# Sixteen merge sigmoid tiles per layer computed behind the gates and passed through DRAM

**Trace summary.** How to read it: one execution, slowest core, us unless ns; L and a number is a source line. 1 busy time by engine, 2 the same in 40 slices (tenths; PEclk the granted TensorE clock), 3 DMA queues, 4 the chain that set the end, 5 groups by cost and what they waited for, 6 DMA issues and landing times.

```text
span 1501.6 us, 21097 instructions; the slowest of 8 cores (1472.7 to 1501.6 us)
## 1 busy us (share of the span) xinstructions
PE 1158.9 (77%) x7648; PEld 639.4 (43%) x7648; DVE 967.8 (64%) x1421; ACT 668.6 (45%) x1148; POOL 126.2 (8%) x175
## 2 busy tenths in 40 slices
PE   0336897179766769999799599818877688999995
PEld 0116743144434534444344485405433454444442
DVE  5989799925445678896746567985444663235456
ACT  2366652426565653332136455444555553222242
POOL 2910002200000020000000000000000000000000
PEclk9757999589986559999988678959988557999998
DMA  9994549951303102548747936701132100359214
GB/s 170 197 145 134 143 124 134 145 99 25 36 17 52 38 1 43 92 89 173 145 84 138 223 56 128 78 11 57 25 39 39 33 15 0 43 91 216 30 57 168
DMA packets 172181, 132.69 MB, mean 88 GB/s; under 512 B 52720, under 2 KB 145456, under 8 KB 171056
## 3 DMA queue, kind: packets, MB, share of 16 engines
q1 hardware_dynamic: 85520, 90.35, 25.4%
q0 software_dynamic: 86560, 41.00, 23.6%
HBM read 132.76 MB, written 39.55 MB: 115 GB/s over the span
## 4 chain that ended last, share of the span: by engine, by line
PE 54%; DVE 24%; ACT 10%; issue 6%; DMA 5%; SPq 0%; DVEq 0%; ACTq 0%
PE ps L1787 13%; PE ps L1851 8%; PE ps L1789 6%; PE ps L1392 4%; PE ps L1101 4%; PE ps L1385 4%; DVE T L1191 3%; DVE T L1193 3%; PE ps L1332 2%; DMA tb_bt<-stg 2%; PE ps L1049 2%; ACT hT L790 1%; DMA xs_scr<-xo 1%; DVE T L1192 1%; DVE E L1222 1%
## 5 line engine op out<-in xcount | busy, mean ns | idle before, releaser
L1787 PE MATMUL ps<-hT,wbf 128*128 128x512 bf16 x1024 | 246.0, 384 | 15.1 <-DVE tAb L1821 7.9
L1805 ACT ACTIVATE sg<-ps 128x512 f32<-128x512 f32 x128 | 76.4, 597 | 252.2 <-PE ps L1789 248.7
L1787 PEld LDWEIGHTS ps<-hT,wbf 128*128 128x128 bf16 x1024 | 99.2, 99 | 136.8 <-issue 25.0
L1851 PE MATMUL ps<-mg,wbf 128*128 128x512 bf16 x512 | 125.7, 412 | 4.7 <-DVE mg L1822 4.7
L1255 PE MATMUL ps<-hT,wbf 128*128 128x512 bf16 x512 | 112.6, 381 | 0.0
L502 POOL DMA_DIRECT2D wbf<-w_in x42 | 37.1, 884 | 771.6 <-PE ps L1789 323.1
L1817 DVE TENSOR_TENSOR mg<-sg,ps 128x512 bf16<-128x512 f32 x64 | 43.9, 686 | 79.8 <-ACT sg L1805 78.6
L1891 DVE SCALAR_TENSOR_TENSOR xo<-ps,gate_l,xo 128x512 f32<-128x512 f32 x64 | 46.9, 748 | 60.4 <-PE ps L1851 60.3
L1851 PEld LDWEIGHTS ps<-mg,wbf 128*128 128x128 bf16 x512 | 53.2, 104 | 76.0 <-issue 44.2
L1821 DVE TENSOR_TENSOR tAb<-sg,ps 128x512 f32<-128x512 f32 x64 | 44.0, 687 | 63.5 <-ACT sg L1805 62.6
L1101 PE MATMUL ps<-wbf,hT 128*128 128x256 bf16 x512 | 69.1, 303 | 16.9 <-ACT hT L1906 9.8
(11 more groups left out here) (257 smaller groups left out, 2183.1 us busy)
## 6 DMA issues: line engine op xcount, KB each, us to landing
wbf<-w_in POOLq DMA_DIRECT2D x32, 512.0 KB, 8.3
wbf<-w_mod POOLq DMA_DIRECT2D x24, 512.0 KB, 22.4
xt<-x SPq DMA_DIRECT2D x4, 2048.0 KB, 41.8
tb_bt<-stg SPq DMA_DIRECT2D x32, 256.0 KB, 3.0
Bt<-tb_bt SPq DMA_DIRECT2D x8, 1024.0 KB, 8.9
GT<-tb_gt SPq DMA_DIRECT2D x16, 512.0 KB, 6.8
xo<-x SPq DMA_DIRECT2D x4, 2048.0 KB, 20.7
xs_scr<-xo SPq DMA_DIRECT2D x4, 2048.0 KB, 13.3
```

The costliest lines, as they stand in the source:

```text
L1787: pe.i.matmul(b1[:], wm[:, kt, oc2 * 128:(oc2 + 1) * 128], hTs(kt, tt * 512, 512), start=(kt == 0), stop=(kt == 7))
L1805: s_ma.inc(act.i.activation(SG[q % 2][:], PS[(q % 2) * 2][:], AF.Sigmoid), l, part, b, oc2, tt)
L1851: mm = pe.i.matmul(PS[q % 6][:], wv[oc // 2][:, kt, (oc % 2) * 128:(oc % 2 + 1) * 128], mg[:, kt * T + tt * 512: kt * T + (tt + 1) * 512], ...
```

**Timings so far.**

| what | value |
|---|---|
| median, lowest, highest of 3 runs | 1487.47, 1481.9, 1526.23 us |
| span of the profiled execution, slowest core (core 5) | 1501.6 us |
| spans of the 8 cores in it | 1472.7 to 1501.6 us |
| busy: TensorE, VectorE, ScalarE, GpSimd | 1158.9, 967.8, 668.6, 126.2 us |
| chain that ended last, by engine | PE 54%, DVE 24%, ACT 10%, issue 6%, DMA 5% |
| S5 chain on VectorE, first step to last state copied | about 208 to 299 us (layer 0), 917 to 1008 us (layer 1) |
| merge | 557 to 751 us (layer 0), 1251 to 1421 us (layer 1) |

**Computes.**

```python
mod = silu(cond) @ w_mod + b_mod                  # shift, scale, gate
h = rmsnorm(x, norm_g) * (1 + scale) + shift
proj = h @ w_in                                   # 4624 columns
u_a, gate_a, q, k, v, gate_b, g_low, m_a, m_b = split(proj)
y_a = s5_branch(u_a) * silu(gate_a)               # bidirectional complex scan
y_b = gla_branch(q, k, v, g_low) * silu(gate_b)   # chunked gated linear attention
merged = sigmoid(m_a) * (y_a @ w_pa) + sigmoid(m_b) * (y_b @ w_pb)
x = x + gate * (merged @ w_o)
```

**Patch.** Per layer, the first 16 of the 64 merge sigmoid tiles (the first two weight blocks of merge gate A) are computed right after the gate tiles, as tiles 32 to 47 of that stage. ScalarE writes each sigmoid as bf16 to one of four small buffers, and SyncE's queue stores it in DRAM (128 KB each). In the merge the first 16 tiles have only the 4 branch matmuls, with four PSUM banks in turn; their sigmoids are fetched from DRAM into six buffers. The weight blocks are ordered anew: in layer 0 the 16 remaining modulation blocks are spread among the gate tiles (4 after tile 15, 4 after 23, 4 after 31, 2 after 39, 2 after 47), with the two merge blocks between them. ScalarE's state copies are placed by new tile numbers, state 0 of layer 0 after tile 33 instead of 27. The table work of layer 1 in the merge of layer 0 is spread anew: 4 steps in the first 16 tiles, 0.9 of a step per tile afterwards.

```diff
+NM = 16
+    SG_D = [nc.dram_tensor("sg_d%d" % l, [128, NM * 512], BF16, kind="Internal") for l in range(DEPTH)]
...
+    LATE_MODS = [(0, b) for b in range(8, 12)] + [(1, b) for b in range(12)]
+    MODS_AFTER = {15: LATE_MODS[0:4], 23: LATE_MODS[4:8], 31: LATE_MODS[8:12], 39: LATE_MODS[12:14], 47: LATE_MODS[14:16]}
...
             wblk("ga", l, b, w_in_d, 8, 512 + b * 256, 256)
+        mods(l, 15)
         for b in range(2):
             wblk("gb", l, b, w_in_d, 8, 2048 + b * 256, 256)
-        if l + 1 < DEPTH:
-            for b in range(8, 12):
-                wblk("mod", l, b, w_mod_d, 8, b * 256, 256)
-            for b in range(12):
-                wblk("mod", l + 1, b, w_mod_d, 8, b * 256, 256)
+            mods(l, 23 + 8 * b)
+        for b in range(NM // 8):
+            wblk("m0", l, b, w_in_d, 8, 2576 + b * 256, 256)
+            mods(l, 39 + 8 * b)
...
+    def sp_sg_out(l):
+        for k in range(NM):
+            sp.wait_ge(s_sga, l, k)
+            s_sgs[k % 4].inc(sp.i.dma_start(out=SG_D[l].ap()[:, k * 512:(k + 1) * 512], in_=SGS[k % 4][:]), l, k)
+
+    def sp_sg_in(l):
+        for k in range(NM):
+            if k == 0:
+                sp.wait_ge(s_om, l, 0, 1, NTT - 1)
+                sp.wait_ge(s_sv, l, 1, "T", NT - 1, 1)
+            if k < 4:
+                sp.wait_ge(s_sgs[k], l, NM - 4 + k)
+            if k >= 6:
+                sp.wait_ge(s_mv, l, *MERGE[k - 6])
+            s_sgl[k % 6].inc(sp.i.dma_start(out=SGL[k % 6][:], in_=SG_D[l].ap()[:, k * 512:(k + 1) * 512]), l, k)
...
     def act_chain(l):
-        at = {27: [0], 28: [1], 30: [2], 31: list(range(3, 16))}
+        at = STATES_AT[l]
...
+        for k in range(NM):
+            act.wait_ge(s_sgm, l, k)
...
+            s_sga.inc(act.i.activation(SGS[k % 4][:], PS[(32 + k) % 6][:], AF.Sigmoid), l, k)
+            for i in at.get(32 + k, []):
+                state(i)
...
+    STATES_AT = [{33: [0], 34: [1], 36: [2], 37: [3], 39: [4], 40: [5], 42: [6], 43: [7], 45: [8], 46: [9], 47: list(range(10, 16))},
+                 {27: [0], 28: [1], 30: [2], 31: [3], 33: [4], 34: [5], 36: [6], 37: [7], 39: [8], 40: [9], 42: [10], 43: [11], 45: [12], 46: [13], 47: [14, 15]}]
...
     def pe_gates(l):
...
-        if l + 1 < DEPTH:
-            for b in range(8, 12):
-                pe_mod(l, b)
-            for b in range(12):
-                pe_mod(l + 1, b)
+            pe_mods_after(l, q)
+        for k in range(NM):
+            q = 32 + k
+            wv = pe_w("m0", l, k // 8)
+            if k < 6:
+                pe.wait_ge(s_gae, l, q - 6)
+            else:
+                pe.wait_ge(s_sga, l, k - 6)
+            for kt in range(8):
+                mm = pe.i.matmul(PS[q % 6][:], wv[:, kt, (k // 4 % 2) * 128:(k // 4 % 2 + 1) * 128], hTs(kt, k % 4 * 512, 512), start=(kt == 0), stop=(kt == 7))
+            s_sgm.inc(mm, l, k)
+            pe_mods_after(l, q)
...
     def steps_at(q):
-        return (q + 1) * 3 // 4
+        if q < NM:
+            return (q + 1) // 4
+        return NM // 4 + (q - NM + 1) * 9 // 10
...
     def pe_merge(l):
...
+            b1, b2 = PS[(q % 2) * 2], m_bank(q)
+            if q < NM:
+                if q >= 4:
+                    pe.wait_ge(s_mv, l, *MERGE[q - 4])
+            else:
+                wm = pe_w("m%d" % part, l, b)
                 pe.wait_ge(s_mv, l, *MERGE[q - 2])
-            for kt in range(8):
+            for kt in range(8 if q >= NM else 0):
                 pe.i.matmul(b1[:], wm[:, kt, ...], hTs(kt, tt * 512, 512), ...)
...
     def dve_merge(l, tab):
+            if q < NM:
+                dve.wait_ge(s_sgl[q % 6], l, q)
+                s_mv.inc(dve.on(dve.i.tensor_tensor(mg[:, o:o + 512], SGL[q % 6][:], ps2[:], ALU.mult), s_mm, l, part, b, oc2, tt), l, part, b, oc2, tt)
-            if l == 0 and q in (51, 56, 60):
-                dve_pos_wo({51: 0, 56: 1, 60: 2}[q])
+            if l == 0 and q in (52, 62):
+                dve_pos_wo({52: 0, 62: 1}[q])
```

More of the change, by code:

```diff
@@ L151, in build @@
     modr = Region(227968)("modr", 32, F32)
+    r = Region(224640)
+    SGS = [r("sgs%d" % i, 512, BF16) for i in range(3)]
+    SGS.append(Region(228096)("sgs3", 512, BF16))
     gate_l = keep("gate_l", 8, F32)
@@ L181, in build @@
     tab1_start = r.top
+    r = Region(151936)
+    SGL = [r("sgl%d" % i, 512, BF16) for i in range(6)]
+    assert r.top == tab1_start
+    r = Region(tab1_start)
     XO = [None] + [r("xo%d" % i, 8 * 512, F32) for i in range(1, NTT)]
@@ L410, in build @@
     s_ow = stream("o_w")
+    s_sgm = stream("sg_mm")
+    s_sga = stream("sg_a")
+    s_sgs = [stream("sg_st%d" % i, 16) for i in range(4)]
+    s_sgl = [stream("sg_ld%d" % i, 16) for i in range(6)]
     s_mm = stream("mg_mm")
@@ L424, in wblk, with mods @@
         blocks.append((name, l, i, w, kt, c0, n))
+    LATE_MODS = [(0, b) for b in range(8, 12)] + [(1, b) for b in range(12)]
+    MODS_AFTER = {15: LATE_MODS[0:4], 23: LATE_MODS[4:8], 31: LATE_MODS[8:12], 39: LATE_MODS[12:14], 47: LATE_MODS[14:16]}
+    def mods(l, q):
+        if l == 0:
+            for ll, b in MODS_AFTER.get(q, []):
+                wblk("mod", ll, b, w_mod_d, 8, b * 256, 256)
     for b in range(8):
@@ L448, in build @@
                 wblk("p%d" % part, l, b, wp, 4, b * 256, 256)
-                wblk("m%d" % part, l, b, w_in_d, 8, mcol + b * 256, 256)
+                if part == 1 or b >= NM // 8:
+                    wblk("m%d" % part, l, b, w_in_d, 8, mcol + b * 256, 256)
         for b in range(4):
@@ L485, in w_end @@
             return s_wom, (l, NTT - 1, i * 2 + 1)
+        if name == "m0" and i < NM // 8:
+            return s_sgm, (l, i * 8 + 7)
         return s_mm, (l, int(name[1]), i, 1, NTT - 1)
@@ L1242, in act_chain @@
                 state(i)
+        for k in range(NM):
+            act.wait_ge(s_sgm, l, k)
+            if k == 0:
+                act.wait_ge(s_tm, l, "Z", 7, 1)
+            if k >= 4:
+                act.wait_ge(s_sgs[k % 4], l, k - 4)
+            elif l == 1:
+                act.wait_ge(s_sgs[k % 4], 0, NM - 4 + k)
+            s_sga.inc(act.i.activation(SGS[k % 4][:], PS[(32 + k) % 6][:], AF.Sigmoid), l, k)
+            for i in at.get(32 + k, []):
+                state(i)
         if l + 1 < DEPTH:
             act_mod1()
+    STATES_AT = [{33: [0], 34: [1], 36: [2], 37: [3], 39: [4], 40: [5], 42: [6], 43: [7], 45: [8], 46: [9], 47: list(range(10, 16))},
+                 {27: [0], 28: [1], 30: [2], 31: [3], 33: [4], 34: [5], 36: [6], 37: [7], 39: [8], 40: [9], 42: [10], 43: [11], 45: [12], 46: [13], 47: [14, 15]}]
     def pe_gates(l):
@@ L1257, in pe_gates, with pe_mods_after @@
             pe_pieces(l, IN_G[l].get(q, []))
-        if l + 1 < DEPTH:
-            for b in range(8, 12):
-                pe_mod(l, b)
-            for b in range(12):
-                pe_mod(l + 1, b)
+            pe_mods_after(l, q)
[10 more added lines that the diff above has]
+            pe_mods_after(l, q)
+    def pe_mods_after(l, q):
+        if l == 0:
+            for ll, b in MODS_AFTER.get(q, []):
+                pe_mod(ll, b)
     def pe_y(l):
@@ L1276, in pe_y @@
                         else:
-                            pe.wait_ge(s_gae, l, 30 + p if p < 2 else 24 + p)
+                            pe.wait_ge(s_sga, l, NM - 6 + (p - NM - 26) % 6)
                     for gi in range(2):
@@ L1362, in act_gla_in @@
         act.wait_ge(s_so, l)
+        for i in range(4):
+            act.wait_ge(s_sgs[i], l, NM - 4 + i)
         for tt in range(NTT):
@@ L1769, in steps_at @@
     def steps_at(q):
-        return (q + 1) * 3 // 4
-    AFTER = {3: [("K0",)]}
+        if q < NM:
+            return (q + 1) // 4
+        return NM // 4 + (q - NM + 1) * 9 // 10
+    AFTER = {7: [("K0",)]}
     for n, (what, b) in enumerate([("B", b) for b in range(8)] + [("Z", b) for b in range(NG[1])]):
+        ready = min(q for q in range(64) if steps_at(q) >= 3 * n + 3)
         for i in range(2):
-            AFTER.setdefault(4 * n + 7 + 2 * i, []).append((what, b, i))
+            AFTER.setdefault(ready + 3 + 2 * i, []).append((what, b, i))
     def pe_merge(l):
@@ L1780, in pe_merge @@
         for q, (part, b, oc2, tt) in enumerate(MERGE):
-            wp, wm = pe_w("p%d" % part, l, b), pe_w("m%d" % part, l, b)
-            if q >= 2:
+            wp = pe_w("p%d" % part, l, b)
+            src = ya if part == 0 else yb
+            b1, b2 = PS[(q % 2) * 2], m_bank(q)
[4 more added lines that the diff above has]
+                wm = pe_w("m%d" % part, l, b)
                 pe.wait_ge(s_mv, l, *MERGE[q - 2])
-            src = ya if part == 0 else yb
-            b1, b2 = PS[(q % 2) * 2], PS[(q % 2) * 2 + 1]
-            for kt in range(8):
+            for kt in range(8 if q >= NM else 0):
                 pe.i.matmul(b1[:], wm[:, kt, oc2 * 128:(oc2 + 1) * 128], hTs(kt, tt * 512, 512), start=(kt == 0), stop=(kt == 7))
@@ L1796, in pe_merge, with m_bank @@
                         pe_pieces(1, [item])
```

(19 more changed lines are left out.)

**Effect.** The kernel now needs 1.5% less time.

| | before | after |
|---|---|---|
| median of 4 runs | 1484.68 us | 1466.39 us |
| ratio to the kernel before, 95% interval | | 0.9854 [0.9815, 0.9893] |
| spans of the 8 cores in the profiled execution | 1472.7 to 1501.6 us | 1446.5 to 1467.3 us |

The kernel is 1.5% faster, about 22 us by the ratio and 18 us by the medians. The medians take in every run, also one of each kernel in which some cores ran at a lower granted clock and which took 1526.23 and 1515.97 us; the ratio leaves such runs out. The profile's slowest core is core 5 before and core 1 after, so stages are compared by their median over the 8 cores. They are read from the first and last starts of the instructions that bound them. "Chain" runs from the first result of VectorE's first pass to the start of the last state copy.

A forecast was written before the change was run, and what follows sets the result against it. The prediction took the merge to be bound by TensorE, with VectorE becoming the limit in layer 0's merge and DMA saturated in its chain. Terms: -26 + 1 - 14 + 20 = -19 us, from 1487 to 1468 us, range 1446 to 1490.

The forecast's parts named there:

- The merge of layer 1: Merge of layer 1, bound by TensorE: 16 of 64 tiles (30.6 us) leave, 2 to 5 us lost to waits, gain about 26 us.
- 1 us charged in the chain: Chain of layer 1: moved matmuls nearly fit TensorE's idle windows of 12.9 and 20.0 us, cost 1 us.
- The merge of layer 0: Merge of layer 0: VectorE, busy 43.4 of 50 us, becomes the limit, so the gain is only 14 us.
- The chain of layer 0: Chain of layer 0, DMA saturated: state 0 waits for sigmoid tile 33, second pass ends near 320 instead of 297; 20 us lost.
- the sum by queued bytes alone: Chain of layer 0: from bytes queued ahead, state 0 was put at about 283 us instead of 260.
- A few us were forecast to come back after the chain: After the chain of layer 0: later transfers collide less, giving back a few us, counted within the 20 us lost.
- The sum, -19 us: Whole kernel: -26 + 1 - 14 + 20 = -19 us, from 1487 to 1468 us.

**Why the prediction held, and where its terms were off.**

The main cause of the gain is the merge of layer 1: with 16 of its 64 sigmoid tiles computed behind the gates it fell from 171.2 to 144.5 us, and the layer's S5 chain (the serial recurrence on VectorE) kept its 87.4 us, because TensorE had stood idle for 36 us behind that chain; 9.1 us of that idle time are left. With the change in layer 1 alone the kernel ran at 0.9804 of the time before; with the change in layer 0 alone at 1.005. The whole came to 0.9854, 1466.39 us against a forecast of 1468.

- **The merge of layer 1 was forecast to give 26 us, with 1 us charged in the chain.** It gave 26.7, and the chain lost nothing. TensorE was that stage's limit, so time fell nearly as TensorE's matmul time did (30.3 us).
- **The merge of layer 0 was forecast to give only 14 us, since VectorE would become the limit.** It gave 19.2 us. On core 1 TensorE's busy time in the stage fell from 180.6 of 191 us to 156.1 of 174 us, while VectorE's was 146.3 of 174 us, 84%: 48.6 of 50 us in the middle, but 38.9 of the last 59. By these shares VectorE was the limit only in part of the stage; no run took its table work out to show it. This term was 5 us too small.
- **The chain of layer 0 was forecast to lose 20 us net, because the copy of state 0 now stands behind sigmoid tile 33 and so behind the modulation blocks.** The mechanism is right. With the copies placed ahead of these tiles and nothing else changed, the chain went from 118.2 to 89.7 us; with seven eighths of the late modulation's bytes left out, to 100.4 us. The size was off: state 0 came 29.8 us later, not 23, and the chain lost 30.8 us. The term that was too small is the sum by queued bytes alone. Leaving out those bytes took back 17.2 us; 12.6 us of the delay stayed. What the sum left out is the compute that can start only when a block has landed: the block of gates 24 to 31 landed at 269 us on core 1, and its 16.5 us of matmuls, four modulation blocks and the first moved tiles came after it in series, up to 291.5 us. A part of the 16.5 us is the clock, granted at 0.76 from 265 to 285 us: in layer 1, at 1.00, 94 such matmuls took 20.0 us (965 to 985 us), so that 64 would take 13.6 us, an estimate. The sigmoid stores to DRAM added 7.5 us of waits for free buffers, mostly hidden behind the chain's own pace once it ran (the second pass took 41.5 us from state 0 on core 1 against 39.8).
- **A few us were forecast to come back after the chain, as transfers collide less.** 2.9 us did between y and merge: TensorE's wait for the load of the table GT, 1.8 to 5.3 us on the 8 cores before, fell to 0 to 0.9 us.
- **The sum, -19 us, met -18 by the medians and -22 by the ratio.** The stages that it names also add up to -18.0 us (-26.7 + 0 - 19.2 + 30.8 - 2.9). That is partly luck: the net loss at the chain of layer 0 was 8 us larger than forecast, the merge of layer 0 gave 5 us more and layer 1 nearly 2 us more. The stretch from the projection of layer 0 to layer 1's chain was 5.6 us shorter, but not by the change: in the profile before, two cores ran there at a granted clock of 0.81 and took 165.0 and 167.6 us where two others, at 1.00, took 145.1 and 145.5, and with layer 0 left as before the stretch took 145.5 us.

The Trainium skill, page "PSUM — Partial Sum Buffer", section "Engine vs sequencer instructions", says that the queues of ScalarE, VectorE and GpSimd are strict first in, first out. The trace agrees: the copy of state 0 needed nothing from the sigmoid tiles ahead of it, VectorE was done with its input at 262 us, and it ran at 291.5 us behind them; placed ahead of them it ran at 261.2 us (core 0).

**What to carry to other kernels.**

Before moving work into another engine's idle time, look for what its engines' program order places behind that work: here a serial chain grew by 31 us because of the copies that now followed the moved tiles. Reordering them alone gave 28.5 us of the chain back, 18.3 us at the start of the next stage and about 8 us of the kernel by the ratio: what waited behind the chain had limits of its own. Treat each stage of a repeated block by itself. The same edit gave 29 us in the layer with free DMA and cost 7 us (2 to 13) in the layer where DMA was full. When a queue of weights is the limit, follow each consumer's own block through the queue and add the compute that can only start after it, not just the bytes.

**What the runs showed of the hardware.**

A 512 KB block of w_in, whose load had a median of 9.1 us from issue to landing over the kernel, took 35.7 us behind modulation blocks at 157 to 183 GB/s, and still 22.1 us when seven eighths of their bytes were gone. A 128 KB store of a sigmoid tile took 8.2 us in that stretch against a median of 3.0 us; it goes through another queue than the weights. The Trainium skill, page "DMA: Bandwidth & Descriptors", section "SWDGE vs HWDGE vs iDMA", says that the two kinds of queue feed different internal queues of the same DMA engines, which take them in turn. These durations fit that; no run here measured the sharing by itself.

In the 20 us of the changed kernel in which TensorE worked only 2.7 us (core 1, 245 to 265 us), its mean granted clock was 0.64, and 0.76 in the next 20, between its two levels of 0.50 (1.2 GHz) and 1.00 (2.4 GHz); it was back at 1.00 in the 20 us after that.
